# Two mixers' last attentions: first rows split into the normed input's buffer, turned probabilities copied ahead of weights, GLA keys decayed two units sooner

## The diff under test

The first four blocks of `cat` are split into hn_hi and hn_lo (source "pn") in place of mn_hi and mn_lo, in the first step of A and D in place of the third. mixout0a and mixout1a read them there. In A and D, the normalising of pairs 2 and 3 (VectorE) moves from the head of the next step to behind the copy-out of pairs 0 and 1; ScalarE copies the second turned half of steps 3 and 4 ahead of the units that follow, and squares the memory's keys in two halves. In the GLA mixer the product of the keys with their decay (line 1871) goes two units sooner in VectorE's order.

```diff
-        add(f"mixout{n}a", cols(wo, 0, D), KB // 2, "F", "mn", fill, turn=turn)
+        add(f"mixout{n}a", cols(wo, 0, D), KB // 2, "F", "pn", n, turn=turn)
...
-                    att("A", [[memv[0:2], []], [memv[2:4], memv[4:6]], [memv[6:8] + [(0, 4)], []], [half[0:1], half[1:3]], [half[3:4], half[4:5]],
+                    att("A", [[memv[0:2], [(0, 4)]], [memv[2:4], memv[4:6]], [memv[6:8], []], [half[0:1], half[1:3]], [half[3:4], half[4:5]],
                               [half[5:6], half[6:8]]], final=True)
...
+                 "pn": (hn_hi, hn_lo, pn_hi_ready, pn_lo_ready, KB // 2)}
...
@@ ScalarE, attend
                 for m in range(6):
-                    if m == 4 and kind in "AD":
-                        key_squares("AD".index(kind))
+                    turned_early = m >= 3 and kind in "AD"
+                    if m == 5 and kind in "AD":
+                        key_squares("AD".index(kind), 4)
                     take(between[m][0])
                     if 1 <= m <= 4 and kind != "B":
                         copy_turned(2 * m - 2)
                     if m < 4:
                         exponent(m)
+                    if m == 4 and kind in "AD":
+                        key_squares("AD".index(kind), 0)
                     if m >= 2:
                         high_out(m - 2)
+                    if m <= 4 and turned_early:
+                        copy_turned(2 * m - 1)
                     take(between[m][1])
-                    if 1 <= m <= 4:
+                    if 1 <= m <= 4 and not turned_early:
                         copy_turned(per * m - 1)
...
-                nc.scalar.activation(key_sq, memk_out, ACT.Square).then_inc(keys_sq, 1)
+                nc.scalar.activation(key_sq[:, k:k + 4, :], memk_out[:, k:k + 4, :], ACT.Square).then_inc(keys_sq, 1)
...
@@ VectorE
+            def part_split(c, blocks):
+                n = c.conv
+                for k in blocks:
+                    dve.wait_ge(pn_hi_ready, KB // 2 * n + k + 1)
+                    nc.vector.tensor_tensor(hn_lo[:, k, :], cat[:, k, :], hn_hi[:, k, :].bitcast(F32), ALU.subtract)\
+                        .then_inc(pn_lo_ready, 1)
...
                     nc.vector.tensor_copy(cat[:, out0 + m, :], wide[:, 3, 0:T]).then_inc(att_out, 1)
+                    if m < 2 and kind in "AD":
+                        normalise(m + 2)
                     if final:
-                        cat_split(c, [out0 + m])
+                        cat_split(c, [out0 + m], kind)
...
-                    if 1 <= m <= 4 and kind != "B":
+                    if 1 <= m <= 4 and (kind == "E" or kind != "B" and m <= 2):
                         normalise(m - 1)
...
@@ VectorE, gla_gates
-                take(between[3:6])
-
-            def gla_scores(between):
+                take(between[3:4])
                 dve.wait_ge(out_evac, state.evac)
                 dve.wait_ge(gla_act, 6)
+                nc.vector.tensor_tensor(g_kdec, g_k, work[:, 0:4, :], ALU.mult).then_inc(gla_dve, 1)
+                take(between[4:6])
+
+            def gla_scores(between):
                 flat = lambda v: v.rearrange("p h t -> p (h t)")
-                nc.vector.tensor_tensor(g_kdec, g_k, work[:, 0:4, :], ALU.mult).then_inc(gla_dve, 1)
                 take(between[0:1])
```

More of the change, by code:

```diff
@@ L256, in build @@
         mn_hi_ready, mn_lo_ready = sem("mn_hi_ready"), sem("mn_lo_ready")
+        pn_hi_ready, pn_lo_ready = sem("pn_hi_ready"), sem("pn_lo_ready")
         silu_done, hid_mul, hid_hi_ready, hid_lo_ready = sem("silu_done"), sem("hid_mul"), sem("hid_hi_ready"), sem("hid_lo_ready")
@@ L450, in order @@
                     head(work[:, 16:24, :], 8, 64, ["odd"] * 4 + [("odd", 1)] * 4, memk[0:4], memk[4:8])
-                    att("D", [[memv[0:2], []], [memv[2:4], memv[4:6]], [memv[6:8] + [(0, 4)], []], [half[0:1], half[1:3]], [half[3:4], half[4:5]],
+                    att("D", [[memv[0:2], [(0, 4)]], [memv[2:4], memv[4:6]], [memv[6:8], []], [half[0:1], half[1:3]], [half[3:4], half[4:5]],
                               [half[5:6], half[6:8]]], final=True)
@@ L538, in build, with blocks_before @@
         lam_sum, lam_exp, neg_lam = small[:, 40:42], small[:, 42:44], small[:, 44:45]
-        fills = {"hn": (hn_hi, hn_lo, hn_hi_ready, hn_lo_ready), "mn": (mn_hi, mn_lo, mn_hi_ready, mn_lo_ready)}
+        fills = {"hn": (hn_hi, hn_lo, hn_hi_ready, hn_lo_ready, KB), "mn": (mn_hi, mn_lo, mn_hi_ready, mn_lo_ready, KB),
+                 "pn": (hn_hi, hn_lo, pn_hi_ready, pn_lo_ready, KB // 2)}
+        def blocks_before(k, final):
+            return KB // 2 if final in ("A", "D") and k == KB // 2 else 0
         def forget_z(i):
@@ L605, in unit @@
                 else:
-                    a_hi, a_lo, r_hi, r_lo = fills[u.src]
+                    a_hi, a_lo, r_hi, r_lo, of_fill = fills[u.src]
                 fresh = u.src != "hid" and (i == 0 or units[i - 1][8:10] + (units[i - 1].k0,) != u[8:10] + (u.k0,))
@@ L612, in unit @@
                         if fresh:
-                            pe.wait_ge(r_hi, 8 * u.need + u.k0 + j + 1)
-                            pe.wait_ge(r_lo, 8 * u.need + u.k0 + j + 1)
+                            pe.wait_ge(r_hi, of_fill * u.need + u.k0 + j + 1)
+                            pe.wait_ge(r_lo, of_fill * u.need + u.k0 + j + 1)
                         nc.tensor.matmul(bank, wh[:, j, :], a_hi[:, u.k0 + j, :], start=u.first and j == 0, stop=False)
@@ L1018, in take @@
                     if isinstance(i, tuple):
-                        cat_split(state.at, range(*i))
+                        part_split(state.at, range(*i))
                         continue
@@ L1088, in residual @@
                     act.wait_ge(mn_lo_ready, 8 * c.fill)
+                if name in ("mixout0", "mixout1"):
+                    act.wait_ge(unit_done, l.u0)
                 late = 2 if name in PARTED else 0
@@ L1140, in cat_split, with cat_split_blocks @@
                     cat_split_blocks([k])
-            def cat_split_blocks(blocks):
+            def cat_split_blocks(blocks, final=None):
                 for k in blocks:
-                    nc.scalar.activation(mn_hi[:, k, :], cat[:, k, :], ACT.Copy).then_inc(mn_hi_ready, 1)
+                    nc.scalar.activation(mn_hi[:, k, :], cat[:, k, :], ACT.Copy)\
+                        .then_inc(mn_hi_ready, 1 + blocks_before(k, final))
+            def part_split(c, blocks):
+                if c.group:
+                    act.wait_ge(att_out, c.group)
+                act.wait_ge(head_normed, c.head)
+                if c.conv:
+                    act.wait_ge(conv_done, 4 * c.conv)
+                act.wait_ge(unit_done, last_reader["hn", c.gen - 1] + 1)
+                for k in blocks:
+                    nc.scalar.activation(hn_hi[:, k, :], cat[:, k, :], ACT.Copy).then_inc(pn_hi_ready, 1)
             def head_norm(c, src, nb, per, gain, before, after):
@@ L1186, in high_out @@
                         act.wait_ge(att_out, c.group + m + 1)
-                        cat_split_blocks([out0 + m])
+                        if m == 0 and kind in "AD":
+                            act.wait_ge(unit_done, last_reader["mn", c.fill - 1] + 1)
+                        cat_split_blocks([out0 + m], kind)
                 for m in range(6):
-                    if m == 4 and kind in "AD":
-                        key_squares("AD".index(kind))
+                    turned_early = m >= 3 and kind in "AD"
+                    if m == 5 and kind in "AD":
+                        key_squares("AD".index(kind), 4)
                     take(between[m][0])
@@ L1196, in attend, with key_squares @@
                         exponent(m)
+                    if m == 4 and kind in "AD":
+                        key_squares("AD".index(kind), 0)
                     if m >= 2:
                         high_out(m - 2)
+                    if m <= 4 and turned_early:
+                        copy_turned(2 * m - 1)
                     take(between[m][1])
-                    if 1 <= m <= 4:
+                    if 1 <= m <= 4 and not turned_early:
                         copy_turned(per * m - 1)
-            def key_squares(n):
+            def key_squares(n, k):
                 act.wait_ge(biased, 16 if n == 0 else 28)
-                nc.scalar.activation(key_sq, memk_out, ACT.Square).then_inc(keys_sq, 1)
+                nc.scalar.activation(key_sq[:, k:k + 4, :], memk_out[:, k:k + 4, :], ACT.Square).then_inc(keys_sq, 1)
             def cross_attend(c, n, xq, xo):
@@ L1534, in write_out, with cat_split @@
                                                    ALU.mult, ALU.mult).then_inc(normed, 1)
-            def cat_split(c, blocks):
+            def cat_split(c, blocks, final=None):
                 for k in blocks:
@@ L1539, in cat_split, with part_split @@
                     nc.vector.tensor_tensor(mn_lo[:, k, :], cat[:, k, :], mn_hi[:, k, :].bitcast(F32), ALU.subtract)\
-                        .then_inc(mn_lo_ready, 1)
```

(9 more changed lines are left out.)

## What the kernel has to compute

```python
# layer 0 (even mixer), heads of 64
a_out = forgetting_attention(aq, ak, av, cum_logf)           # att "A"
b_out = rms_norm(differential_attention(bq, bk, bv, lam), subln_gain) * (1.0 - lambda_init)
mixed = concatenate([a_out, b_out]) @ w_out
# layer 1 (odd mixer)
c_out = short_conv_mixer(c_b, c_c, c_h, conv_w)
d_out = chunk_band_attention(dq, dk, dv, rel_table)          # att "D"
mixed = concatenate([c_out, d_out]) @ w_out
# both then: x = x + mixed; x = x + memory_cross_attention(rms_norm(x), rms_norm(mem), ...)
# layer 3 (GLA mixer), chunks of 64
b = cumsum(log_a); b_last = b[..., -1:]
q_t, k_t = q * exp(b), k * exp(-b)
scores = where(causal, q_t @ k_t.T, 0)
kv = (k * exp(b_last - b)).T @ v
```

## The kernel as it stood

| | before |
|---|---|
| median of 3 (lowest to highest) | 2191.09 us (2190.98 to 2192.3) |
| profiled execution | 2190.47 us, span 2188.7 us |
| PE busy | 2143.5 us, 98% of the span |
| DVE (VectorE) busy | 1506.4 us, 69% |
| ACT (ScalarE) busy | 1180.7 us, 54% |
| chain that ended last | PE 89%, DVE 6%, ACT 3%, issue 2% |
| DMA | mean 179 GB/s |
| granted TensorE clock | 0.998 |

### Its profile

How to read it: one execution, slowest core, us unless ns; L and a number is a source line. 1 busy time by engine, 2 the same in 40 slices (tenths; PEclk the granted TensorE clock), 3 DMA queues, 4 the chain that set the end, 5 groups by cost and what they waited for, 6 DMA issues and landing times.

```text
span 2188.7 us, 44916 instructions
## 1 busy us (share of the span) xinstructions
PE 2143.5 (98%) x18345; PEld 2100.7 (96%) x18345; DVE 1506.4 (69%) x2247; ACT 1180.7 (54%) x1851; POOL 109.1 (5%) x133
## 2 busy tenths in 40 slices
PE   7999999999999999999999999999999999999998
PEld 7999888999999999889999999989999999999998
DVE  7666767676666767677666666678666666667664
ACT  6655556565456553565554554456544544556443
POOL 1000001010010010011000000001000000001001
PEclk9999999999999999999999999999999999999999
DMA  9556434276565566344656665634656665536653
GB/s 288 190 188 191 144 115 144 89 247 195 179 207 190 185 215 203 120 144 142 206 188 198 193 193 191 228 116 155 212 188 197 194 193 183 174 106 204 195 187 100
DMA packets 384635, 392.77 MB, mean 179 GB/s; under 512 B 6848, under 2 KB 383040, under 8 KB 384304
## 3 DMA queue, kind: packets, MB, share of 16 engines
q1 hardware_dynamic: 382400, 382.84, 54.9%
q0 software_dynamic: 1600, 6.78, 0.9%
q10 hardware_dynamic: 432, 0.26, 0.0%
HBM read 388.81 MB, written 1.05 MB: 178 GB/s over the span
## 4 chain that ended last, share of the span: by engine, by line
PE 89%; DVE 6%; ACT 3%; issue 2%; DMA 0%; ACTq 0%; POOLq 0%; POOL 0%; DVEq 0%
PE acc L615 25%; PE acc L616 25%; PE acc L619 25%; DVE w_lo L1436 2%; PE acc L633 2%; PE acc L634 2%; PE acc L635 2%; PE acc L584 1%; ACT w_hi L1012 1%; PE acc L586 1%; PE acc L585 1%; PE wide L812 1%; PE wide L694 1%; PE wide L781 0%; DVE hn_lo L1489 0%
## 5 line engine op out<-in xcount | busy, mean ns | idle before, releaser
L1436 DVE TENSOR_TENSOR w_lo<-raw,w_hi 128x1024 fp32r<-128x1024 f32 (+2 forms) x790 | 899.1, 1141 | 474.4 <-ACT w_hi L1012 472.1
L1012 ACT ACTIVATE w_hi<-raw 128x1024 fp32r<-128x1024 f32 (+2 forms) x790 | 776.3, 989 | 803.6 <-PE acc L619 735.0
L615 PE MATMUL acc<-hn_hi,w_hi 128*128 128x256 f32 x3328 | 782.4, 278 | 12.7 <-DVE hn_lo L1489 12.7
L616 PE MATMUL acc<-hn_lo,w_hi 128*128 128x256 f32 x3328 | 777.3, 277 | 0.0
L615 PEld LDWEIGHTS acc<-hn_hi,w_hi 128*128 128x128 f32 x3328 | 625.9, 188 | 16.3 <-issue 15.5
L616 PEld LDWEIGHTS acc<-hn_lo,w_hi 128*128 128x128 f32 x3328 | 626.0, 188 | 0.5 <-issue 0.5
L619 PE MATMUL acc<-hn_hi,w_lo 128*128 128x256 f32 x3328 | 446.0, 276 | 0.0
L619 PEld LDWEIGHTS acc<-hn_hi,w_lo 128*128 128x128 f32 x3328 | 409.0, 188 | 0.1
L615 PE MATMUL acc<-hid_hi,w_hi 128*128 128x256 f32 x1408 | 328.6, 276 | 0.0
L616 PE MATMUL acc<-hid_lo,w_hi 128*128 128x256 f32 x1408 | 328.6, 276 | 0.0
L615 PEld LDWEIGHTS acc<-hid_hi,w_hi 128*128 128x128 f32 x1408 | 264.3, 188 | 0.0
(11 more groups left out here) (254 smaller groups left out, 2195.9 us busy)
## 6 DMA issues: line engine op xcount, KB each, us to landing
raw<-in_ffn_w_in SPq DMA_DIRECT2D x87, 1024.0 KB, 5.1
raw<-in_ffn_w_out SPq DMA_DIRECT2D x32, 1024.0 KB, 5.4
raw<-in_ffn_pre_w_gate SPq DMA_DIRECT2D x22, 1024.0 KB, 5.4
raw<-in_ffn_pre_w_up SPq DMA_DIRECT2D x22, 1024.0 KB, 5.3
raw<-in_ffn_post_w_gate SPq DMA_DIRECT2D x22, 1024.0 KB, 5.4
raw<-in_ffn_post_w_up SPq DMA_DIRECT2D x22, 1024.0 KB, 5.4
raw<-in_x_w_kv SPq DMA_DIRECT2D x16, 1024.0 KB, 5.5
raw<-in_ffn_pre_w_down SPq DMA_DIRECT2D x16, 1024.0 KB, 5.2
```

What stands on the lines that cost most here:

```text
L615: nc.tensor.matmul(bank, wh[:, j, :], a_hi[:, u.k0 + j, :], start=u.first and j == 0, stop=False)
L616: nc.tensor.matmul(bank, wh[:, j, :], a_lo[:, u.k0 + j, :], start=False, stop=False)
L1012: nc.scalar.activation(w_hi[:, u.slot, 0:u.nk, :], raw[:, u.raw % RING, 0:u.nk, P * u.half:P * u.half + P], ACT.Copy).then_inc(w_hi_ready, 1)
L1436: nc.vector.tensor_tensor(w_lo[:, u.slot, 0:u.nk, :], raw[:, u.raw % RING, 0:u.nk, P * u.half:P * u.half + P], w_hi[:, u.slot, 0:u.nk, :]. ...
```

## Measured

The edit hardly moved the run time (-0.25%).

| | before | after |
|---|---|---|
| median of 11 runs each (lowest to highest) | 2192.16 us (2190.98 to 2192.66) | 2186.32 us (2185.47 to 2186.95) |
| ratio, 95% interval | | 0.9975 (0.9967 to 0.9982) |
| span of the profiled execution | 2188.7 us | 2184.2 us |
| PE busy | 2143.5 us | 2143.8 us |
| DVE, ACT busy | 1506.4, 1180.7 us | 1505.7, 1180.6 us |

The kernel became 5.8 us faster, with an interval of 3.9 to 7.2 us (0.9982 and 0.9967 times 2192). No engine does less work: what went is, for the most part, idle time of TensorE. These are TensorE's waits over the whole span after the change; they answer to the earlier trace rows. Columns as there; L590 is the old L584 (first matmuls of a new norm), L740 the old L734 (turning a pair), L923 the GLA scores.

What follows compares the result with a forecast made beforehand. The prediction took TensorE, 98% busy, to bound the kernel, so only its waits could be won. Two attentions' 4.0 us plus GLA's 0.4 us made 4.4 us, 2186.7 us; predicted 2186.8 us, range 2184.4 to 2189.0 us.

Steps and rivals of the forecast that it cites:

- Waits removed inside an attention: TensorE in each of two attentions: turned-copy wait shrinks about 1.1 us, normalised-pair and other-copy waits go; about 2.7 us gained.
- What is left of it per attention: Each attention gives what VectorE's chain gains, 1.7 to 2.2 us, say 2.0 us; 4.0 us for two.
- the giving back at the next norm's first weights: Line 584, behind each attention: the remainder of TensorE's 2.7 us gain returns as a longer wait.
- the way to the slower side: First-step splits, held behind ScalarE's first exponentials, delay both attentions' first normalised pair about 3 us each: 2193 us; slower 0.03.
- nearly without a gap: VectorE, from the splits at 345 us to the weight split ending at 376.6 us, has almost no idle time.
- The short wait that was forecast for the last split block: Part of TensorE's gain inside an attention returns as a short wait for the last split block of `cat`.
- GLA, 0.4 us forecast in place of the 2.1 us wait: GLA scores: the 2.1 us key wait goes, but TensorE waits for VectorE's products, ending about 0.4 us sooner; 0.4 us gained.
- The sum, 4.4 us and 2186.7 us: Whole kernel: 4.0 us from two attentions plus 0.4 us from GLA; faster by over 0.2% 0.47, within 0.2% 0.50.

## Review

### Why the prediction was right, and what it missed

**Main cause.** TensorE lost idle time in three places, two attentions (A and D) and the GLA mixer. Each gave less than the wait removed there, since behind it TensorE waits for a chain in which VectorE and ScalarE hand work to each other, and that chain became shorter by less. In the traces attention A and its output product went from 60.45 to 58.63 us, attention D from 60.35 to 58.63 us, and the GLA mixer from 103.27 to 102.75 us. That is 4.06 us of the 5.8 us measured (2192.16 to 2186.32 us, interval 3.9 to 7.2 us). About 1 us more went behind the last stores, for no shown reason. With VectorE's work alone cut, sixteen residual adds from 256 to 32 columns and one GLA product from four heads to one, and TensorE's work as it was, the kernel took 2183.99 us, and the three stages shrank by 1.96 us: this chain, not TensorE's own work, set the end of these stages.

**Waits removed inside an attention, 2.7 us forecast: right.** After the change the waits in A are 0.7 us in place of 1.7 + 0.4 + 1.2 = 3.3 us, so 2.6 us went; in D the same.

**What is left of it per attention, 2.0 us forecast: right in mechanism, slightly too large.** It was 1.82 and 1.72 us. The forecast named the giving back at the next norm's first weights; that wait grew from 1.02 to 1.73 us behind A. Behind D it was 1.40 and 1.34 us, but the kernel before, traced a second time, has 1.02 us there as well. It missed a second term, which it had only as the way to the slower side: the four splits now stand ahead of the first normalised pair on VectorE. That pair is ready 330.02 + 1.03 = 331.05 us into the span and TensorE turns it at 331.10, 13.60 us after its first scores where it was 13.33 before. The price is 0.3 us per attention, not the 3 us of that slower side.

The forecast also called VectorE nearly without a gap from the splits to the last weight split. It was not: in the kernel before it waits there for ScalarE eight times, 4.1 us in all, the two longest of them here:

```profile
347.91 0.43 DVE L1539 TENSOR_TENSOR mn_lo<-keep,mn_hi 128x256 fp32r<-128x256 f32 x1 [1.21 <-ACT mn_hi L1144]
353.65 0.43 DVE L1539 TENSOR_TENSOR mn_lo<-keep,mn_hi 128x256 fp32r<-128x256 f32 x1 [0.98 <-ACT mn_hi L1144]
```

The 1.4 us of splits that moved brought VectorE's copy-out of the first pair 1.0 us nearer to the first scores (346.29 - 316.47 = 29.82 us, then 346.32 - 317.50 = 28.82 us), as the 0.3 us of the late first pair comes off. The waits for ScalarE behind it shrank from 4.1 to 3.4 us. These two make the 1.8 us. The short wait that was forecast for the last split block does not show among the listed waits.

**Which part gave what.** With only the four splits moved to the first step, each attention with its output product gave 0.64 and 0.54 us; with the softmax reorder alone, A gave 1.12 us. The sum, 1.76 us, is A's 1.82 within 0.1 us. So the two parts add up: with the early splits the wait for the turned copy fell from 1.7 to 0.7 us, with the reorder the waits at pairs 2 and 3 went. The three moves inside the reorder were not told apart.

**GLA, 0.4 us forecast in place of the 2.1 us wait: right.** The wait for the decayed keys went and one of 1.68 us for the scaled keys and queries came. The reorder alone gave 0.52 us in its stage, and with three heads of four left out of the product ahead of the new wait, that wait fell to 0.9 us.

**The sum, 4.4 us and 2186.7 us, against 5.8 us and 2186.32 us: the gain 1.4 us too small, the nearness of the time in part luck.** The forecast took 2191.1 us of three runs as the start, and 11 runs of the kernel before have a median of 2192.16 us. That start, 1.1 us too low, hides most of the 1.4 us missing from the gain. The stages' 4.06 us leave 1.8 us, and the forecast had no term for two things.

The first is the end of the program. From the start of the last stores to the end of the span it is 5.85 and 5.71 us in two traces of the kernel before, and 5.94 and 5.71 us with the softmax or the GLA reorder alone. It is 4.83 to 4.85 us in the four kernels that split into the normed input's buffer, early or late. So 0.9 to 1.0 us goes with that part of the change and with no wait of TensorE. The cause is open.

The second is TensorE's clock. With the four splits put back beside the turned copy, and all else changed, the 1.7 us wait returned, the granted clock fell to 0.50 behind it in both attentions, the stretches took 60.5 us each and the kernel 2189.25 us with a spread of 3.0 us, where the changed kernel has 1.5. The two traces of the kernel before show no such spell there, but its timed runs point to them: 29 of 48 have a mean granted clock under 0.998, and the median of all 48, 2191.83 us, lies 0.65 us above that of the 19 at 0.998. All 11 runs of the changed kernel have 0.998. As an estimate from these figures, 4.06 us of stages, 0.9 to 1.0 us at the end and 0.65 us of clock make 5.6 to 5.7 us. Which places of the kernel before the lower clocks come from is not shown. With only the splits moved, which leaves no 1.7 us wait for the turned copy, 4 of 11 runs still have 0.997.

### What to carry to other kernels

Where the busiest engine waits, look for the next place at which it meets the engines that prepare its operands (the helpers): a wait removed is kept only as far as the helpers' whole chain up to there gets shorter. Work of a helper is best moved to a step where that helper was idle anyway, but count what then stands behind it: here a move that saved 1.0 us at the copy cost 0.3 us at the first pair. If a wait goes because an operand is made sooner, check the second operand before crediting it.

### What the runs showed of the hardware

TensorE's granted clock, full (2.4 GHz) elsewhere in these stretches, fell to 0.50 (the level of 1.2 GHz) just behind the attention's 1.7 us wait for the turned copy in 5 of 10 places: none in two traces of the kernel before, one of two with the softmax reorder alone, two of two with the GLA reorder alone and with the splits late. It never fell in the 6 places with a wait of 0.7 us, and not behind the 1.7 us wait at the GLA scores in three traces. Ahead of the wait for the turned copy TensorE had been fully busy. The cost up to the next norm was 0.64 and 0.74 us with the GLA reorder alone, where TensorE's later waits at pairs 2 and 3 shrank (1.19 to 0.84 us, and 0.4 us to none), and 1.2 us with the reordered softmax (60.5 against 59.33 us). Behind the 2.1 us wait for the GLA keys it fell in 1 of 4 traces: from 1919 to 1928 us the clock was 0.81, and the stage took 104.80 us in place of 103.27. The program of A and D is the same in the kernel before, with no spell in four places, and with the GLA reorder alone, with two in two. A wait of the same program is thus followed by a spell in some executions and not in others. A single profile can differ from the median by 1 to 2 us: that of the kernel before took 2190.47 us (median 2192.16), that of the softmax reorder alone 2193.19 us at a mean clock of 0.995 (median 2191.04).

A fall needs no listed wait. In all eight traces the clock falls to 0.50 once more ahead of attention A, during or just behind 16 matmuls that use 8 of the 128 rows of weights. In the kernel before:

```profile
221.84 3.71 PE L843 MATMUL wide<-keep,mats 8*128 8x256 f32 x16
226.00:228.00 2.00, 2.00 (x11) 2.00 (x11) 2.00 (x7) 1.84 (x2) 0.00 (x0) 0.50 0.72 167
```

The Trainium skill, TensorE: Matmul & The Clock Gate, section "Part 1: The HAM clock gate", has the same two levels and names idleness as what brings the lower one. The traces agree with the levels, 0.50 and 1.00 in the rows of the experiments (the 0.85 is a mean over a fall). They agree with idle time ahead of the falls in A and D, where it was a single wait of 1.7 us, in some executions. The fall at 226 us had matmuls ahead of it and no listed wait.
